# Hybrid attention layer: index dots, scores and value products from float32r splits to plain float32, two heads on the halves of the array

## The chip, the core and the metric

The kernel runs on one NeuronCore of a Trainium2 chip. The metric is the time of one execution in microseconds of device time; of several runs the median stands. One execution is also recorded by the hardware profiler; its span runs from the first to the last instruction of the program.

## What is computed

The reference is one decoder layer over 512 tokens of width 1024, all in float32. It is cut here to what the change touches.

```python
mod = silu(c) @ w_ada + b_ada                       # six vectors of 1024
h = modulate(x, norm1_g, shift1, scale1)
q, k, v, qi, ki, wi, u_pool, g_attn, g_pool = split_cols(h @ w_in, IN_SIZES)
q, k = rms_norm(q per head), rms_norm(k per head)   # 8 heads of 64
qi = qi.reshape(B, S, 4, 64) * 64 ** -0.5;  wi = wi * 4 ** -0.5
# per block of 128 queries:
ilog = einsum('bqhd,bsd->bqhs', qi, ki)             # index dots, 4 index heads
iscore = einsum('bqhs,bqh->bqs', relu(ilog), wi)    # causal; -inf behind the query
sel = top_k(iscore, 128)
s = q . k[sel] * 64 ** -0.5 - slope[h] * dist       # scores
p = softmax(s)
attn = einsum('bhqk,bqkhd->bqhd', p, v[sel])        # value products
y_attn = attn @ w_attn_br
y_pool = multiscale_pool(u_pool) @ w_pool_br
x = x + gate1 * ((sigmoid(g_attn) * y_attn + sigmoid(g_pool) * y_pool) @ w_out)
x = x + gate2 * conv_ffn(modulate(x, norm2_g, shift2, scale2))
```

## The kernel before

Every engine runs its own list of instructions, written out by hand; semaphores order the engines against each other. Activations lie transposed, channels on partitions and the 512 tokens along the free axis.

**Split products.** An operand is split into a high part, rounded to float32r, and a low part, the rest (`THREE`, L65). A product is then three float32r matmuls: high by high, high by low, low by high. For weights ScalarE writes the high part (L734) and GpSimd the low part (L652); TensorE runs the 16 products of the high weights (L1487) and then the 8 of the low weights (L1496) of one 128-column chunk over 1024 channels. `product` (L1512) does both.

**Index stage.** For each of the four query chunks (L1645 on), TensorE runs the high products, one index group, the low products and a second index group; `index_dots` (L1620) is called for chunks 1 to 3, which are query blocks of 256, 384 and 512 keys. A group takes two index heads, `e` 0 on partitions 0 to 63 and `e` 1 on 64 to 127, into the banks `SC[0]` and `SC[1]`, three float32r matmuls each in the order product, head. ScalarE takes the relu (L783), VectorE the weighted sum. `squares` (L1635) sums squares for the norm of queries and keys by float32 matmuls of two columns.

**Selection.** VectorE takes 16 rounds of max and replace (`top_rounds`, L1212), beside products of the pooling inputs, values and keys on TensorE. `v_turn` and `k_turn` (L1657, L1667) transpose values and key roots. `k_normed` (L1265) leaves the normed keys in `kraw`; `k_high` (L825) and GpSimd's `k_low` (L686) split them into `kT`.

**Attention.** There are 32 steps, one for each head and block of 128 queries; `step_of` (L74) takes two heads by turns and the blocks in the order of 128, 512, 256 and 384 keys. In slot `t` TensorE does, in this order: the scores of steps `t` and `t` + 1 where `t` is even (L1723, one group as in the index stage, three float32r matmuls for each head), the transposes of the probabilities of step `t` - 3 (L1735), half of a filler, and the value products of step `t` - 4 (L1756). The fillers (`FILLERS`, L60) are products that don't depend on attention: a `gp` or `ga` chunk has 16 high and 8 low matmuls of 512 columns, a `pb` chunk 8 and 4; the even slot runs the high ones, the odd slot the low ones. VectorE adds the distance term to the scores (L1319), makes the bias (L1323) and scales the probabilities (L1330); ScalarE takes the exponential (L922) and copies the transposed probabilities (L930); VectorE subtracts that copy to get the low part (`low_of`, L1175, its instruction is L1176). Value products of a step with n key tiles are 3n matmuls of 128 columns into 64 partitions of a head bank, always 0 to 63. When a head is finished (`finished`, L80), ScalarE and VectorE write its high and low part into `qT`, which the output products `ab` read.

**After attention** come the output projection, the second norm and the gated MLP; their lines are not touched. `gate_sums` (L1585, its matmuls at L1589) holds two plain float32 products of 512 columns in each call.

Of the kernel before, what the change touches and what calls it, by code (L numbers as in the profile page):

```python
# [79 lines left out]
def finished(t):  # L80

    pair, e = divmod(t - 2 * NT - 3, 2 * NT)
    return (pair, e) if pair >= 0 and e < 2 else None


def filler(t):
# [7 lines left out]
    "qi": ("in", C_QI, KD, "dve", 2), "kw": ("in", C_KI, KD, "dve", 1), "q": ("in", C_Q, KD, "dve", 2),  # L94
# [119 lines left out]
def build_layer(nc, x, c, w_ada, b_ada, norm1_g, w_in, q_norm_g, k_norm_g, w_attn_br, w_pool_grp, pool_scale,  # L214
# [17 lines left out]
    with ExitStack() as ctx:  # L232
# [56 lines left out]

        qT = arena("qT", [P, 2, KA, S], F32R, 0)  # L290
        kT = arena("kT", [P, 2, KA, S], F32R, 16)
        vS = arena("vS", [P, NT, 2, H, HD], F32R, 32)
# [4 lines left out]
        qiT = arena("qiT", [P, 2, 2, S], F32R, 64)  # L297
        kiT = arena("kiT", [P, 2, S], F32R, 72)
# [16 lines left out]
        pT = arena("pT", [P, 2, 2, S], F32R, 80)  # L315
# [93 lines left out]
        k_hi = sem("k_hi")  # L409
        k_lo = sem("k_lo")  # L410
# [9 lines left out]
        v_hi = sem("v_hi")  # L420
        v_lo = sem("v_lo")
# [13 lines left out]
        pt_hi = sem("pt_hi")  # L435
        pt_lo = sem("pt_lo")
# [182 lines left out]
        def _(pool):  # L619
# [66 lines left out]
            def k_low(m):  # L686
                pool.wait_ge(k_hi, m + 1)
                pool.tensor_tensor(kT[:, 1, m, :], kraw[:, m, :], kT[:, 0, m, :].bitcast(F32),
                                   ALU.subtract).then_inc(k_lo, 1)

# [28 lines left out]
        def _(act):  # L719
# [55 lines left out]
            me.did(act.activation(kiT[0:HD, 0, :], b[0:HD, :], ACT.Copy), part_hi)  # L775
            me.did(act.activation(kiT[HD:P, 0, :], b[0:HD, :], ACT.Copy), part_hi)
# [14 lines left out]
            for m in range(KA):  # L791
                for k in index_steps(m)[:3]:
                    index_relu(k)
                chunk(("q", m))
                squared(m, ("q", m))
                me.did(act.activation(qT[:, 0, m, :], bank(("q", m))[:, :], ACT.Copy, scale=qgain[:, 0:1]), part_hi)
                for k in index_steps(m)[3:]:
                    index_relu(k)

            def v_high(m):  # L800
                act.wait_ge(v_t, m + 1)
                me.did(act.activation(vS[:, :, 0, 2 * m:2 * m + 2, :],
                                      PT[m % 2][:, :].rearrange("p (t h d) -> p t h d", t=NT, h=2), ACT.Copy), v_hi)
# [20 lines left out]

            def k_high(m):  # L825
                act.wait_ge(kn_ok, m + 1)
                me.did(act.activation(kT[:, 0, m, :], kraw[:, m, :], ACT.Copy), k_hi)
# [31 lines left out]
            v_high(0)  # L859
            v_raw(2)  # L860
            v_high(1)
            v_raw(3)
            v_high(2)
            k_raw(0)
            v_high(3)
# [13 lines left out]
            k_high(0)  # L879
            mixed(KA - 1)  # L880
            k_high(1)

            def alibi_terms(t):

                h, i = step_of(t)
                n = (i + 1) * P
                if t == 0:
                    act.wait_ge(sel_ok, NT - 1)
                if t >= 2:
# [5 lines left out]
            k_high(2)  # L895
            k_high(3)
# [11 lines left out]
            for t in range(SLOTS):  # L908
                if finished(t) is not None:
                    m, e = finished(t)  # L910
                    act.wait_ge(pv_ok, t - 4)
                    me.did(act.activation(qT[e * HD:(e + 1) * HD, 0, m, :], HEADS[e][0:HD, :], ACT.Copy), head_hi)
# [12 lines left out]
                if 3 <= t < STEPS + 3:  # L925
                    n = (step_of(t - 3)[1] + 1) * P
                    act.wait_ge(prob_t, t - 2)
                    if t >= 5:
                        act.wait_ge(pv_ok, t - 4)
                    me.did(act.activation(pT[:, (t - 3) % 2, 0, 0:n], PT[(t - 3) % 2][:, 0:n], ACT.Copy), pt_hi)  # L930
# [118 lines left out]
        def _(dve):  # L1049
# [128 lines left out]
            for m in range(2):  # L1178
                dve.wait_ge(part_hi, m + 1)
                low_of(qiT[:, 1, m, :], bank(("qi", m))[:, :], qiT[:, 0, m, :], drained["dve"])  # L1180
            mod_rows(3, 2)
            mod_rows(3, 3)
            dve.wait_ge(part_hi, 4)
            b = bank(("kw", 0))
            me.did(dve.tensor_tensor(kiT[HD:P, 1, :], b[0:HD, :], kiT[0:HD, 0, :].bitcast(F32), ALU.subtract))
            low_of(kiT[0:HD, 1, :], b[0:HD, :], kiT[0:HD, 0, :], drained["dve"])
# [37 lines left out]
            for n in range(KA):  # L1224
                for k in index_steps(n)[:3]:
                    index_sum(k)

                dve.wait_ge(part_hi, 4 + n + 1)
                me.did(dve.scalar_tensor_tensor(out=qT[:, 1, n, :], in0=bank(("q", n))[:, :], scalar=qgain[:, 0:1],
                                                in1=qT[:, 0, n, :].bitcast(F32), op0=ALU.mult, op1=ALU.subtract),  # L1230
                       drained["dve"])
# [4 lines left out]
            def v_low(m):  # L1236
                dve.wait_ge(v_hi, m + 1)
                low_of(vS[:, :, 1, 2 * m:2 * m + 2, :], PT[m % 2][:, :].rearrange("p (t h d) -> p t h d", t=NT, h=2),
                       vS[:, :, 0, 2 * m:2 * m + 2, :], v_lo)

            def mixed(g):
                dve.wait_ge(part_hi, 4 + KA + g + 1)
# [37 lines left out]
            for m in range(3):  # L1280
                top_rounds(1)
                v_low(m)
            v_low(3)
# [29 lines left out]
            for t in range(SLOTS):  # L1313
# [18 lines left out]
                if 3 <= t < STEPS + 3:  # L1332
                    n = (step_of(t - 3)[1] + 1) * P
                    slot = (t - 3) % 2
                    dve.wait_ge(pt_hi, t - 2)
                    low_of(pT[:, slot, 1, 0:n], PT[slot][:, 0:n], pT[:, slot, 0, 0:n], pt_lo)
                if finished(t) is not None:
                    m, e = finished(t)
                    r = slice(e * HD, (e + 1) * HD)
                    dve.wait_ge(head_hi, 2 * m + e + 1)  # L1340
                    low_of(qT[r, 1, m, :], HEADS[e][0:HD, :], qT[r, 0, m, :], head_lo)
# [138 lines left out]
        def _(pe):  # L1480
# [139 lines left out]
            def index_dots(n):  # L1620
# [36 lines left out]
            def v_turn(m):  # L1657
# [3 lines left out]
                if m >= 2:  # L1661
                    pe.wait_ge(v_lo, m - 1)
# [4 lines left out]
            def k_turn(m):  # L1667
                pe.wait_ge(kroot_ok, m + 1)
                if m >= 2:
                    pe.wait_ge(v_lo, m + 1)  # L1670
# [39 lines left out]
            for t in range(SLOTS - 1):  # L1710
                if t < STEPS and t % 2 == 0:

                    h, i = step_of(t)
                    if t % (2 * NT) == 0:
                        pe.wait_ge(k_lo, h // 2 + 1)
                    if t == 0:
                        pe.wait_ge(kn_ok, 2)
                    else:
                        pe.wait_ge(logit_ok, t)
                    for a, b in THREE:  # L1720
                        for e in range(2):
                            r = slice(e * HD, (e + 1) * HD)
                            mm = pe.matmul(SC[e][:, 0:(i + 1) * P], qT[r, a, h // 2, i * P:(i + 1) * P],  # L1723
                                           kT[r, b, h // 2, 0:(i + 1) * P], start=(a, b) == (0, 0), stop=a == 1)
                            if a == 1:
                                mm.then_inc(score, 1)
                if 3 <= t < STEPS + 3:
# [4 lines left out]
                    else:  # L1732
                        pe.wait_ge(pt_lo, t - 4)
# [10 lines left out]
                if 4 <= t < STEPS + 4:  # L1744
                    h, i = step_of(t - 4)
                    pe.wait_ge(pt_lo, t - 3)


                    if t - 4 == 1:
                        who, n = drained_count[max(k for k in range(sch.chunk[FILLERS[0]]) if sch.bank[k] == 2)]  # L1750
                        pe.wait_ge(drained[who], n)
                    if (t - 4) % (2 * NT) < 2 and h >= 2:
                        pe.wait_ge(head_lo, h - 1)
# [7 lines left out]
            pe.wait_ge(head_lo, H)  # L1761
# [118 lines left out]
```

## Time and profile before

| | |
|---|---|
| median of 3 runs | 760.2 us (758.97 to 760.69) |
| the profiled execution, its time | 759.43 us |
| the profiled execution, its span | 757.7 us |
| TensorE busy | 738.3 us, 97% of the span |
| VectorE, ScalarE, GpSimd busy | 401.8, 309.7, 312.7 us |

Busy time of TensorE is the time in which some matmul is under way; matmuls are pipelined and their ends are modelled, so a busy TensorE can still be held up. In the chain of waits, which is followed back from the last instruction, a piece lasts from the end of the one before it to its own end; that makes the pieces of TensorE the real cost of a group of matmuls, where durations of single matmuls overlap. A line such as L1487 belongs to a helper and is used by several stages, so it is read together with its window.

### The profile page before, as it was taken

What the parts mean: (1) busy time and instruction counts of PE and PEld (TensorE: products, weight loads), DVE (VectorE), ACT (ScalarE), POOL (GpSimd) and SP (SyncE); (2) the same over time, 40 slices, a digit from 0 to 9 for tenths busy, and PEclk for the clock granted to TensorE, in tenths of its full rate; (3) what the DMA queues carried; (4) which work ended last, traced back from release to release, by engine and by line L of the source; (5) the groups of instructions that cost most, each with busy time, mean ns of one, the idle gap of its engine ahead of it and who ended that gap; (6) DMA issues with size and microseconds to landing.
All of it is one profiled execution on the core that took longest, in us unless ns stands there. A gap on an engine that the chain in (4) does not pass through costs nothing.

```text
span 757.7 us, 9706 instructions
## 1 busy us (share of the span) xinstructions
PE 738.3 (97%) x3648; PEld 601.3 (79%) x3648; DVE 401.8 (53%) x733; ACT 309.7 (41%) x505; POOL 312.7 (41%) x165
## 2 busy tenths in 40 slices
PE   4989999999999999999999999999999999999997
PEld 3367788888788878888899888888788888888886
DVE  2598699973666782774685435464443433004002
ACT  4234423346665763334455343434434343212120
POOL 1035348454523232547422444443444444443431
PEclk9979999999999999999999999999999999999999
DMA  8996411311131113644328433323323322233401
GB/s 326 381 339 219 171 56 56 112 56 56 57 112 57 58 55 102 257 164 128 101 88 273 112 112 111 91 77 111 101 68 110 112 97 70 84 112 111 137 4 55
DMA packets 83997, 92.77 MB, mean 122 GB/s; under 512 B 2035, under 2 KB 66287, under 8 KB 83951
## 3 DMA queue, kind: packets, MB, share of 16 engines
q1 hardware_dynamic: 82719, 87.43, 35.6%
q10 hardware_dynamic: 1232, 4.72, 1.7%
q8 instruction: 29, 0.48, 0.3%
q14 instruction: 17, 0.14, 0.1%
HBM read 90.05 MB, written 2.10 MB: 122 GB/s over the span
## 4 chain that ended last, share of the span: by engine, by line
PE 88%; DVE 5%; DMA 2%; SPq 2%; issue 2%; ACT 1%; ACTq 0%; DVEq 0%
PE bank L1487 39%; PE bank L1507 21%; PE bank L1496 20%; DMA ada<-in_w_ada_dram 2%; SPq L561 1%; PE bank L1529 1%; PE bank L1723 1%; PE bank L1756 1%; DVE logit L1319 1%; PE bank L1641 1%; PE bank L1581 1%; PE bank L1735 1%; DVE prob L1330 1%; PE bank L1630 1%; DVE hT L1144 1%
## 5 line engine op out<-in xcount | busy, mean ns | idle before, releaser
L652 POOL TENSOR_TENSOR wsplit<-stage,wsplit 128x1024 fp32r<-128x1024 f32 (+1 forms) x120 | 275.6, 2300 | 394.2 <-ACT wsplit L734 386.6
L1487 PE MATMUL bank<-hT,wsplit 128*128 128x512 f32 (+1 forms) x1264 | 292.5, 384 | 0.0
L1487 PEld LDWEIGHTS bank<-hT,wsplit 128*128 128x128 f32 x1264 | 229.7, 188 | 45.7 <-issue 0.8
L734 ACT ACTIVATE wsplit<-stage 128x1024 fp32r<-128x1024 f32 (+1 forms) x120 | 119.8, 1001 | 276.7 <-PE bank L1496 191.8
L1496 PE MATMUL bank<-hT,wsplit 128*128 128x512 f32 (+1 forms) x632 | 152.7, 384 | 0.0
L1496 PEld LDWEIGHTS bank<-hT,wsplit 128*128 128x128 f32 x632 | 114.8, 188 | 23.1 <-issue 0.6
L1507 PE MATMUL bank<-wsplit,guT 128*128 128x512 f32 x528 | 119.8, 389 | 0.0
L1507 PEld LDWEIGHTS bank<-wsplit,guT 128*128 128x128 f32 x528 | 99.2, 188 | 20.5
L1445 DVE SCALAR_TENSOR_TENSOR yb<-bank,conv,yb 128x511 f32<-128x511 f32 (+1 forms) x44 | 33.0, 749 | 64.5 <-ACT yb L1024 63.8
L1445 DVE SCALAR_TENSOR_TENSOR ya<-bank,conv,ya 128x511 f32<-128x511 f32 (+1 forms) x44 | 33.0, 749 | 59.7 <-ACT ya L1024 58.9
L1380 DVE TENSOR_TENSOR tmp_last<-bank,gate_row 128x512 f32<-128x512 f32 x8 | 5.5, 688 | 101.7 <-PE bank L1507 101.7
L922 ACT ACTIVATE prob<-logit,sbias,stat 128x128 f32<-128x128 f32 (+3 forms) x32 | 20.9, 654 | 28.2 <-DVE sbias L1323 24.4
L1176 DVE TENSOR_TENSOR pT<-bank,pT 128x128 fp32r<-128x128 f32 (+3 forms) x32 | 15.7, 489 | 26.0 <-ACT pT L930 26.0
L1330 DVE TENSOR_SCALAR prob<-prob,sinv 128x128 f32<-128x128 f32 (+3 forms) x32 | 24.2, 756 | 1.1
L1220 DVE MATCH_REPLACE8 work<-top,work 128x256 f32<-128x256 f32 (+2 forms) x45 | 24.0, 543 | 0.0
L1507 PE MATMUL bank<-wsplit,merged 128*128 128x512 f32 x96 | 22.5, 394 | 0.0
L1217 DVE MAX8 top<-work 128x8 f32<-128x256 f32 (+2 forms) x45 | 22.2, 549 | 0.5
L1756 PEld LDWEIGHTS bank<-pT,vS 128*64 128x64 f32 x240 | 18.7, 135 | 4.7 <-DVE pT L1176 0.9
L1507 PE MATMUL bank<-own,merged 128*128 128x512 f32 x96 | 22.5, 392 | 0.0
L1096 DVE SCALAR_TENSOR_TENSOR macc_early<-ada_early,csil,macc_early 128x1024 f32<-128x1024 f32 x14 | 22.1, 1576 | 0.5
L1507 PEld LDWEIGHTS bank<-wsplit,merged 128*128 128x128 f32 x96 | 18.0, 188 | 4.2 <-issue 0.5
L1507 PEld LDWEIGHTS bank<-own,merged 128*128 128x128 f32 x96 | 17.9, 188 | 3.6
(190 smaller groups left out, 767.3 us busy)
## 6 DMA issues: line engine op xcount, KB each, us to landing
stage<-in_w_up_dram SPq DMA_DIRECT2D x44, 512.0 KB, 5.1
stage<-in_w_in_dram SPq DMA_DIRECT2D x17, 1024.0 KB, 5.3
stage<-in_w_down_dram SPq DMA_DIRECT2D x10, 1024.0 KB, 5.1
ada_early<-in_w_ada_dram SPq DMA_DIRECT2D x8, 1024.0 KB, 10.3
ada<-in_w_ada_dram SPq DMA_DIRECT2D x7, 1024.0 KB, 12.3
ada_mid<-in_w_ada_dram ACTq DMA_DIRECT2D x4, 1024.0 KB, 8.4
stage<-in_w_out_dram SPq DMA_DIRECT2D x4, 1024.0 KB, 5.7
ada_last<-in_w_ada_dram SPq DMA_DIRECT2D x4, 1024.0 KB, 10.5
```

The source lines that it names most:

```text
L652: pool.tensor_tensor(unit_split(n, 1), unit_source(n), unit_split(n, 0).bitcast(F32), ALU.subtract).then_inc(low, 1)
L734: me.did(act.activation(unit_split(n, 0), unit_source(n), ACT.Copy), high)
L922: me.did(act.activation(prob[:, t % 3, 0:n], logit[:, t % 2, 0:n], ACT.Exp, bias=sbias[:, t:t + 1], scale=stat[:, 2, r:r + 1], accum_out=s ...
L1096: me.did(dve.scalar_tensor_tensor(out=acc[:, :], in0=row, scalar=csil[:, k:k + 1], in1=acc[:, :], op0=ALU.mult, op1=ALU.add), mod_sum)
L1217: found = [me.did(dve.max(top8[:, i, :], row_of(src, i))) for i in range(1, NT)]
L1220: me.did(dve.match_replace(out=row_of(work, i), in_to_replace=top8[:, i, :], in_values=row_of(src, i), imm_value=TAKEN))
L1330: me.did(dve.tensor_scalar(prob[:, (t - 1) % 3, 0:n], prob[:, (t - 1) % 3, 0:n], sinv[:, t - 1:t], None, ALU.mult), prob_ok)
L1445: me.did(dve.scalar_tensor_tensor(out=y[:, m % 2, back:], in0=bank((kind, m))[:, 0:S - back], scalar=w, in1=y[:, m % 2, back:], op0=ALU.mu ...
L1487: pe.matmul(out_bank[:, tokens], hi[:, k, :], rhs[:, part, k, tokens], start=k == 0 and part == 0, stop=False)
L1496: mm = pe.matmul(out_bank[:, tokens], lo[:, k, :], rhs[:, 0, k, tokens], start=False, stop=k == nk - 1)
L1507: mm = pe.matmul(out_bank[:, :], rows_of[:, a, k0 + r, t * P:(t + 1) * P], unit_split(n, b)[:, r, :], start=first and r == 0 and (a, b) == ...
L1756: mm = pe.matmul(HEADS[h % 2][0:HD, i * P:(i + 1) * P], vS[:, j, a, h, :], pT[:, t % 2, b, j * P:(j + 1) * P], start=j == 0 and (a, b) == ...
```

## The change

Index queries and keys, queries and keys, values and probabilities are no longer split. Each dot is one plain float32 product in place of three float32r products.

- `qiT`, `kiT`, `vS` and `pT` become single float32 arrays; `query` holds the queries, and the scores read the normed keys from `kraw`. `kT` goes, with its copies (ScalarE) and subtractions (GpSimd).
- Index dots and scores keep two heads on the two row halves; the program issues one float32 matmul for head 0 and one for head 1.
- Value products run in odd slots only, two steps (both heads of a pair for one block) together, by turns of head for each key tile; head `e` goes to partitions 64`e` to 64`e` + 63 of one bank, so on the two column halves. The probabilities have three buffers in place of two.
- Finished heads are written as a pair, 128 partitions at once.
- The banks of `qi`, `kw` and `q` are released by ScalarE's copy, no longer by VectorE's subtraction.

```diff
@@ SOURCES
-    "qi": ("in", C_QI, KD, "dve", 2), "kw": ("in", C_KI, KD, "dve", 1), "q": ("in", C_Q, KD, "dve", 2),
+    "qi": ("in", C_QI, KD, "act", 2), "kw": ("in", C_KI, KD, "act", 1), "q": ("in", C_Q, KD, "act", 2),
@@ GpSimd
-            k_low(0)
-            k_low(1)
             through(("gp", 2))
-            k_low(2)
-            k_low(3)
@@ ScalarE
-                me.did(act.activation(qiT[:, 0, m, :], bank(("qi", m))[:, :], ACT.Copy), part_hi)
+                me.did(act.activation(qiT[:, m, :], bank(("qi", m))[:, :], ACT.Copy), drained["act"])
...
-                    m, e = finished(t)
-                    act.wait_ge(pv_ok, t - 4)
-                    me.did(act.activation(qT[e * HD:(e + 1) * HD, 0, m, :], HEADS[e][0:HD, :], ACT.Copy), head_hi)
+                    m = finished(t)
+                    act.wait_ge(pv_ok, 2 * NT * (m + 1))
+                    me.did(act.activation(qT[:, 0, m, :], HEADS[m % 2][:, :], ACT.Copy), head_hi)
...
-                    me.did(act.activation(pT[:, (t - 3) % 2, 0, 0:n], PT[(t - 3) % 2][:, 0:n], ACT.Copy), pt_hi)
+                    me.did(act.activation(pT[:, (t - 3) % 3, 0:n], PT[(t - 3) % 2][:, 0:n], ACT.Copy), pt_ok)
@@ VectorE
-                if 3 <= t < STEPS + 3:
-                    n = (step_of(t - 3)[1] + 1) * P
-                    slot = (t - 3) % 2
-                    dve.wait_ge(pt_hi, t - 2)
-                    low_of(pT[:, slot, 1, 0:n], PT[slot][:, 0:n], pT[:, slot, 0, 0:n], pt_lo)
@@ TensorE, index dots
-                for a, b in THREE:
-                    for e in range(2):
-                        r = slice(e * HD, (e + 1) * HD)
-                        mm = pe.matmul(SC[e][:, 0:(i + 1) * P], qiT[r, a, h // 2, i * P:(i + 1) * P],
-                                       kiT[r, b, 0:(i + 1) * P], start=(a, b) == (0, 0), stop=a == 1)
-                        if a == 1:
-                            mm.then_inc(i_dot, 1)
+                for e in range(2):
+                    r = slice(e * HD, (e + 1) * HD)
+                    pe.matmul(SC[e][:, 0:(i + 1) * P], qiT[r, h // 2, i * P:(i + 1) * P], kiT[r, 0:(i + 1) * P],
+                              start=True, stop=True).then_inc(i_dot, 1)
@@ TensorE, scores
-                    for a, b in THREE:
-                        for e in range(2):
-                            r = slice(e * HD, (e + 1) * HD)
-                            mm = pe.matmul(SC[e][:, 0:(i + 1) * P], qT[r, a, h // 2, i * P:(i + 1) * P],
-                                           kT[r, b, h // 2, 0:(i + 1) * P], start=(a, b) == (0, 0), stop=a == 1)
-                            if a == 1:
-                                mm.then_inc(score, 1)
+                    for e in range(2):
+                        r = slice(e * HD, (e + 1) * HD)
+                        pe.matmul(SC[e][:, 0:(i + 1) * P], query[r, h // 2, i * P:(i + 1) * P],
+                                  kraw[r, h // 2, 0:(i + 1) * P], start=True, stop=True).then_inc(score, 1)
@@ TensorE, value products
-                if 4 <= t < STEPS + 4:
-                    h, i = step_of(t - 4)
-                    pe.wait_ge(pt_lo, t - 3)
+                if t % 2 and 5 <= t < STEPS + 4:
+                    h, i = step_of(t - 5)
+                    m = h // 2
+                    pe.wait_ge(pt_ok, t - 3)
...
                     for j in range(i + 1):
-                        for a, b in THREE:
-                            mm = pe.matmul(HEADS[h % 2][0:HD, i * P:(i + 1) * P], vS[:, j, a, h, :],
-                                           pT[:, t % 2, b, j * P:(j + 1) * P],
-                                           start=j == 0 and (a, b) == (0, 0), stop=j == i and a == 1)
-                    mm.then_inc(pv_ok, 1)
+                        for e in range(2):
+                            mm = pe.matmul(HEADS[m % 2][e * HD:(e + 1) * HD, i * P:(i + 1) * P],
+                                           vS[:, j, h + e, :], pT[:, (t - 5 + e) % 3, j * P:(j + 1) * P],
+                                           start=j == 0, stop=j == i)
+                            if j == i:
+                                mm.then_inc(pv_ok, 1)
```

## Rows read from the trace of the kernel before

**Rows 1.** The page: TensorE's busy time and share, the clock granted in 40 slices.
```profile
PE 738.3 (97%) x3648; PEld 601.3 (79%) x3648; DVE 401.8 (53%) x733; ACT 309.7 (41%) x505; POOL 312.7 (41%) x165
...
PEclk9979999999999999999999999999999999999999
```

**Rows 2.** Waits of TensorE (PE) and its weight loads: total us, times, longest.
```profile
PE bank L1548 <- DMA xtok<-in_x_dram: 6.0, 1, 6.0
...
PE bank L1723 <- DVE smax L1319: 0.9, 3, 0.4
...
PEld bank L1756 <- DVE pT L1176: 0.9, 3, 0.4
```

**Rows 3.** Windows: length, then busy us of PE, PEld, DVE, ACT, POOL.
```profile
72.00:98.00 26.00, 26.00 (x138) 19.80 (x137) 19.10 (x26) 11.13 (x21) 7.21 (x3) 1.00 0.48 164
113.00:147.00 34.00, 34.00 (x157) 28.13 (x156) 33.59 (x90) 10.50 (x16) 24.26 (x17) 1.00 0.23 65
192.00:300.00 108.00, 107.09 (x718) 87.51 (x717) 69.67 (x196) 67.97 (x155) 32.65 (x19) 1.00 0.22 69
300.00:342.00 42.00, 42.00 (x187) 34.79 (x186) 29.58 (x27) 15.44 (x23) 23.60 (x12) 1.00 0.59 213
```

**Rows 4.** Chain of waits, index stage: start us, us, what; x counts matmuls.
```profile
71.29 0.55 PE bank L1630 x6
71.83 2.07 PE bank L1496 x8
...
79.23 0.72 PE bank L1630 x6
...
87.46 0.90 PE bank L1630 x6
...
96.07 1.81 PE bank L1496 x8
```

**Rows 5.** Chain of waits, attention: scores L1723, value products L1756, transposes L1735.
```profile
183.47 0.48 PE bank L1723 x6
...
196.52 0.59 PE bank L1723 x6
...
211.52 0.36 PE bank L1756 x6
211.88 0.35 PE bank L1735 x3
...
214.42 0.90 PE bank L1723 x6
215.31 0.48 PE bank L1735 x3
...
276.59 0.72 PE bank L1723 x6
...
281.57 0.72 PE bank L1756 x12
```

**Rows 6.** Chain of waits: undisturbed float32r products and two float32 products.
```profile
113.35 3.63 PE bank L1487 x16
...
358.72 1.72 PE bank L1589 x4
```

**Rows 7.** Groups by line and form: shapes, count, busy us, mean ns of one.
```profile
L1756 PE MATMUL bank<-pT,vS 128*64 128x128 f32 x240 | 19.5, 223 | 0.0
```

**Rows 8.** Groups by form on other engines: the dearest subtractions that go.
```profile
L688 POOL TENSOR_TENSOR kT<-kraw,kT 128x512 fp32r<-128x512 f32 x4 | 5.1, 1290 | 10.8 <-ACT kT L827 10.8
L1176 DVE TENSOR_TENSOR pT<-bank,pT 128x512 fp32r<-128x512 f32 x8 | 5.5, 688 | 4.4 <-ACT pT L930 4.4
```

More of the change, by code:

```diff
@@ L80, in finished @@
 def finished(t):
-    pair, e = divmod(t - 2 * NT - 3, 2 * NT)
-    return (pair, e) if pair >= 0 and e < 2 else None
+    pair, r = divmod(t - 2 * NT - 4, 2 * NT)
+    return pair if pair >= 0 and r == 0 else None
 def filler(t):
@@ L288, in build_layer @@
                       for j, n in enumerate((2 * q, 2 * q + 1))] for q in range(KD // 2)]
+        query = arena("query", [P, KA, S], F32, 0)
         qT = arena("qT", [P, 2, KA, S], F32R, 0)
-        kT = arena("kT", [P, 2, KA, S], F32R, 16)
-        vS = arena("vS", [P, NT, 2, H, HD], F32R, 32)
+        vS = arena("vS", [P, NT, H, HD], F32, 32)
         kraw = arena("kraw", [P, KA, S], F32, 24)
@@ L296, in build_layer @@
         wgrp = arena("wgrp", [P, KA, P], F32, 62)
-        qiT = arena("qiT", [P, 2, 2, S], F32R, 64)
-        kiT = arena("kiT", [P, 2, S], F32R, 72)
+        qiT = arena("qiT", [P, 2, S], F32, 64)
+        kiT = arena("kiT", [P, S], F32, 72)
         vraw = arena("vraw", [P, 2, S], F32, 93)
@@ L313, in build_layer @@
         ypool = arena("ypool", [P, KD, S], F32, 64)
-        pT = arena("pT", [P, 2, 2, S], F32R, 80)
+        pT = arena("pT", [P, 3, S], F32, 80)
         logit = arena("logit", [P, 2, S], F32, 93)
@@ L419, in build_layer @@
         v_t = sem("v_t")
-        v_hi = sem("v_hi")
-        v_lo = sem("v_lo")
+        v_ok = sem("v_ok")
         w_step = sem("w_step")
@@ L434, in build_layer @@
         prob_t = sem("prob_t")
-        pt_hi = sem("pt_hi")
-        pt_lo = sem("pt_lo")
+        pt_ok = sem("pt_ok")
         pv_ok = sem("pv_ok")
@@ L774, in _ @@
             me.did(act.activation(wiT[0:IH, :], b[HD:HD + IH, :], ACT.Copy), wi_row)
[L775 to L776 removed]
+            me.did(act.activation(kiT[0:HD, :], b[0:HD, :], ACT.Copy))
+            me.did(act.activation(kiT[HD:P, :], b[0:HD, :], ACT.Copy), drained["act"])
             def index_relu(n):
@@ L795, in _, with v_kept @@
                 squared(m, ("q", m))
-                me.did(act.activation(qT[:, 0, m, :], bank(("q", m))[:, :], ACT.Copy, scale=qgain[:, 0:1]), part_hi)
+                me.did(act.activation(query[:, m, :], bank(("q", m))[:, :], ACT.Copy, scale=qgain[:, 0:1]),
+                       drained["act"])
                 for k in index_steps(m)[3:]:
                     index_relu(k)
-            def v_high(m):
+            def v_kept(m):
                 act.wait_ge(v_t, m + 1)
-                me.did(act.activation(vS[:, :, 0, 2 * m:2 * m + 2, :],
-                                      PT[m % 2][:, :].rearrange("p (t h d) -> p t h d", t=NT, h=2), ACT.Copy), v_hi)
+                me.did(act.activation(vS[:, :, 2 * m:2 * m + 2, :],
+                                      PT[m % 2][:, :].rearrange("p (t h d) -> p t h d", t=NT, h=2), ACT.Copy), v_ok)
             def v_raw(m):
@@ L858, in _ @@
             v_raw(1)
-            v_high(0)
+            v_kept(0)
             v_raw(2)
-            v_high(1)
+            v_kept(1)
             v_raw(3)
-            v_high(2)
+            v_kept(2)
             k_raw(0)
-            v_high(3)
+            v_kept(3)
             mixed(0)
@@ L888, in alibi_terms @@
                     act.wait_ge(sel_ok, NT - 1)
+                    act.wait_ge(kn_ok, 1)
                 if t >= 2:
@@ L1176, in low_of @@
                 me.did(dve.tensor_tensor(out_ap, full, hi.bitcast(F32), ALU.subtract), signal)
-            for m in range(2):
-                dve.wait_ge(part_hi, m + 1)
-                low_of(qiT[:, 1, m, :], bank(("qi", m))[:, :], qiT[:, 0, m, :], drained["dve"])
             mod_rows(3, 2)
             mod_rows(3, 3)
[L1183 to L1186, printed above, removed]
             dve.wait_ge(wi_t, 1)
@@ L1226, in _ @@
                     index_sum(k)
[L1228 to L1231, printed above, removed]
                 for k in index_steps(n)[3:]:
@@ L1279, in _ @@
             pool_mean(3)
[L1280 to L1283, printed above, removed]
+            top_rounds(3)
             for m in range(2):
@@ L1661, in v_turn @@
                 if m >= 2:
-                    pe.wait_ge(v_lo, m - 1)
+                    pe.wait_ge(v_ok, m - 1)
                 for t in range(NT):
@@ L1669, in k_turn @@
                 if m >= 2:
-                    pe.wait_ge(v_lo, m + 1)
+                    pe.wait_ge(v_ok, m + 1)
                 for t in range(NT):
@@ L1714, in _ @@
                     if t % (2 * NT) == 0:
[L1715 to L1718, printed above, removed]
+                        pe.wait_ge(kn_ok, max(h // 2 + 1, 2))
+                    if t:
                         pe.wait_ge(logit_ok, t)
-                    for a, b in THREE:
-                        for e in range(2):
-                            r = slice(e * HD, (e + 1) * HD)
-                            mm = pe.matmul(SC[e][:, 0:(i + 1) * P], qT[r, a, h // 2, i * P:(i + 1) * P],
-                                           kT[r, b, h // 2, 0:(i + 1) * P], start=(a, b) == (0, 0), stop=a == 1)
-                            if a == 1:
-                                mm.then_inc(score, 1)
+                    for e in range(2):
+                        r = slice(e * HD, (e + 1) * HD)
+                        pe.matmul(SC[e][:, 0:(i + 1) * P], query[r, h // 2, i * P:(i + 1) * P],
+                                  kraw[r, h // 2, 0:(i + 1) * P], start=True, stop=True).then_inc(score, 1)
                 if 3 <= t < STEPS + 3:
@@ L1732, in _ @@
                     else:
-                        pe.wait_ge(pt_lo, t - 4)
+                        pe.wait_ge(pt_ok, t - 4)
                     for j in range(i + 1):
@@ L1743, in _ @@
                         sch.unit[name], bank(name), mix if name[0] == "pb" else hT)
-                if 4 <= t < STEPS + 4:
-                    h, i = step_of(t - 4)
-                    pe.wait_ge(pt_lo, t - 3)
-                    if t - 4 == 1:
+                if t % 2 and 5 <= t < STEPS + 4:
+                    h, i = step_of(t - 5)
+                    m = h // 2
+                    pe.wait_ge(pt_ok, t - 3)
+                    if t - 5 == 2 * NT:
                         who, n = drained_count[max(k for k in range(sch.chunk[FILLERS[0]]) if sch.bank[k] == 2)]
                         pe.wait_ge(drained[who], n)
-                    if (t - 4) % (2 * NT) < 2 and h >= 2:
-                        pe.wait_ge(head_lo, h - 1)
+                    if (t - 5) % (2 * NT) == 0 and m >= 2:
+                        pe.wait_ge(head_lo, m - 1)
                     for j in range(i + 1):
-                        for a, b in THREE:
-                            mm = pe.matmul(HEADS[h % 2][0:HD, i * P:(i + 1) * P], vS[:, j, a, h, :],
-                                           pT[:, t % 2, b, j * P:(j + 1) * P],
-                                           start=j == 0 and (a, b) == (0, 0), stop=j == i and a == 1)
-                    mm.then_inc(pv_ok, 1)
+                        for e in range(2):
[4 more added lines that the diff above has]
+                                mm.then_inc(pv_ok, 1)
             low_products(sch.unit[FILLERS[-1]], bank(FILLERS[-1]), hT)
-            pe.wait_ge(head_lo, H)
+            pe.wait_ge(head_lo, KA)
             for m in range(0, KD, 2):
```

29 lines of the change are left out of this document (6 added, 23 removed).

## The prediction

> **What bounds the kernel now.** I read the page's busy shares first: TensorE is busy for 97% of the span and its clock is granted in full in every slice but the third, ahead of the changed code [rows 1]. A busy TensorE may still be waiting, so next come its waits. After the start (6.0 us on x) the longest that touches the changed code is 0.9 us, three times the score group of L1723 waiting for VectorE; the weight loads of the value products wait another 0.9 us for the split probabilities [rows 2]. The windows by stage say the same: in the index stage (72 to 98 us), the selection stage (113 to 147) and the stage behind attention (300 to 342) TensorE is busy for the whole window, in attention (192 to 300) for 107.09 of 108.00 us. VectorE is nearly full at 113 to 147 (33.59 of 34), yet nobody on TensorE waits for it there [rows 3]. So this change is priced as TensorE time. What it takes off VectorE, ScalarE and GpSimd can return at most the waits just named.
>
> **What a dot group costs now.** A group is two heads on the two row halves, three float32r products each, six matmuls. In the chain of waits it takes 0.55, 0.72 and 0.90 us at 256, 384 and 512 columns in the index stage [rows 4], and 0.48, 0.59, 0.72 and 0.90 us at 128 to 512 in attention [rows 5]. From 384 to 512 columns it grows by 0.18 us. An unsplit stream of 512-column products takes 3.63 us for 16, 227 ns each [rows 6], so 128 columns are 53 ns, up to 57 with what each matmul adds; three passes one after another make 0.16 to 0.17 us and six would make over 0.32. The halves therefore work side by side. What is left of 0.90 after three times 0.213 us is 0.26 us of fixed cost, 0.04 of it the 14 ns per matmul by which 227 exceeds 213. The switch to row halves also costs those behind it: the eight products after an index group take 2.07 us against 1.81 undisturbed [rows 4], three transposes take 0.48 us behind scores against 0.35 behind value products [rows 5]. That stays.
>
> **What float32 costs.** L1589 has two float32 products of 512 columns; they appear as four matmuls in 1.72 us [rows 6]. One product is thus two matmuls of 430 ns, each at two cycles a column (512 x 2 / 2.4 GHz = 427 ns). A float32 product costs four passes where the three float32r products cost three.
>
> **Dots after.** The program issues head 0 whole, then head 1. The two matmuls of one product use the same half and can't overlap; the second one of head 0 can run beside the first one of head 1. That makes three turns of two cycles a column: six passes in time, against three now. With the fixed cost at 0.23 us (0.26 less the float32r extra, plus 0.01 for the float32 one) a group takes 0.55, 0.87, 1.19 and 1.51 us at 128 to 512 columns, 4.12 in sum against 2.69 now. Four head pairs: 4 x 1.43 = **+5.7 us**. In the index stage the three sizes come twice: 2 x (3.57 - 2.17) = **+2.8 us**. Nothing covers either, because TensorE has no slack there [rows 3]. The bounds are two turns if both heads overlap wholly and four if they don't overlap at all; they are rivals below.
>
> **Value products after.** Now 240 matmuls, 12 in 0.72 us and 6 in 0.36 us, 60 ns each from the first on [rows 5, 7]: 14.4 us, heads one after another. Afterwards 80 float32 products make 160 matmuls of 128 columns at 430 / 4 = 107.5 ns. In a chain head 0, head 0, head 1, head 1, head 0 and so on, each half's second matmul overlaps the other half's first, so a group of n key tiles takes 2n + 1 turns. For n = 1 to 4 that is 24 turns, times four head pairs 96 x 107.5 ns = 10.3 us: **-4.1 us**. Weight loads don't bind: at the present 60 ns each, 160 make 9.6 us. The unknown is whether using both column halves costs an entry as the row halves do. The lower end is 0, as for the 64-column matmuls of today, whose first is as quick as the rest; the upper end is the 0.23 us of a dot group, 16 groups, +3.7 us. I take 0, because the same 64-column operands on 128 rows are the nearest row.
>
> By the Trainium skill, TensorEngine Tiling, Key Properties, a change of tiling mode drains the array, and column halves are a mode of their own. Row halves agree with that here (the 0.26 us); today's 64-column products show no such entry, and whether they already run in that mode no row here tells. By this rule the sum would be the second rival's.
>
> **What goes from the other engines.** VectorE loses the subtractions of L1176 and L1229 for index queries, keys, queries, values and probabilities; the dearest, 8 of 688 ns at 512 columns, are part of 32 for probabilities. GpSimd loses four of 1290 ns at L688 [rows 8], past which its split of later weights moves up; ScalarE loses the four copies that fed them. Eight head copies and eight subtractions become four of each. None is on TensorE's path except for the two waits of 0.9 us. The probabilities lose the subtraction between their copy and the value products, and these start up to a slot later, with a third buffer. So I take back the 0.9 us, half of the two waits; 0 and 1.8 are the bounds. The remaining half I leave since VectorE's scaling of the probabilities stays in the loop to the next scores. The new waits are loose. The value products wait for a copy that was transposed a slot earlier, with at least a half filler in between; behind them TensorE queues the next scores. Head copies wait for the whole pair, and ScalarE's next exponential stands behind that, but its scores come later on TensorE anyway. At the end, one 128-row copy and one subtraction lie beside the last eight filler products (1.8 us) as now. Banks of qi, kw and q are released by ScalarE, earlier than before. No DMA is moved.
>
> **Sum.** +2.8 + 5.7 - 4.1 - 0.9 = **+3.5 us**. The profiled execution took 759.4 us (span 757.7 and 1.7 around it), so 762.9 by it; it lies 0.8 below the median of 760.2, which gives **763.7 us**. With its own bounds (wait relief 1.8 to 0, fixed cost up to 0.03 either way per group) this case reaches from 762 to 765.5.
>
> **Rivals.**
> - *Both heads overlap wholly (faster).* If the first matmul of head 1 starts with the first of head 0, a dot group takes two turns: 0.23 us plus four passes, 0.48 (no gain below today's, loads bind), 0.66, 0.87 and 1.08 us. Scores +1.6, index dots +0.9, value products 80 turns = 8.6 us, -5.8, waits -0.9: -4.2, so 756.0 us. It decides from the point where the queue gets both first halves before a second half. For it: float32r neighbours overlap today. Against it: today's neighbours are on different halves in program order, while a float32 product's two matmuls follow each other in L1589. Chance 0.11. The Trainium skill, TensorE: Matmul & The Clock Gate, Part 3 (the span model), lets matmuls on different tiles of the array start some 4 ns apart, which would speak for this rival; the float32r groups agree with it, no run so far shows it for float32.
> - *Column halves cost an entry.* +3.7 us on the forecast: 767.4 us. For it: row halves do. Chance 0.2.
> - *Column halves run one after another.* Value products take 160 turns, 17.2 us, +2.8 instead of -4.1, with or without that entry: 770.6 to 774.3 us. For it: no row shows column halves at once. Chance 0.13.
> - *Row halves don't overlap in float32.* Dots take four turns: scores +10.0, index +4.7, total +9.7 with overlapping columns: 769.9; with serial columns as well 776.8. Against it: they overlap in float32r. Chances 0.05 and 0.04.
> - *No visible effect*, the lost overlap being paid back by waits that I don't see: 760. Chance 0.04.
>
> **How the numbers follow.** The forecast has 0.43, and 763.7 us is its time. With the column entry, serial columns and serial rows it makes 0.81; the range from 759.5 to 774.3 holds these and the case of no effect, and leaves out the faster rival and the case with nothing overlapping. A difference of 0.2%, 1.5 us, is about what a measurement can tell here. Faster: the first rival, and a little of the forecast's low tail, 0.13. Same, 758.7 to 761.7: no effect and the rest of that tail, 0.09. Slower 0.78.
>
> **What would show it.** Score groups: 0.55 to 1.51 us would be three turns, 1.08 at 512 two, 1.94 four. Value groups of four key tiles: about 0.97 us, 0.86 if wholly parallel, 1.72 if serial; a first matmul some 0.2 us late would be the entry. The waits of TensorE on VectorE at L1319 and on the probabilities should shrink; stages from 113 to 183 us and from the output projection on should keep their length. Wrong would be the whole account if TensorE showed a new wait in attention of over 3 us.

## The result and the profile after

The changed kernel takes 756.3 us (median of 11 runs, 755.65 to 759.5), the kernel before in the same rounds 761.06 us (11 runs). The ratio is 0.995, with a 95% interval of 0.9936 to 0.9964: faster by some 0.5%, where the prediction had 763.7 against 760.2, slower. The profiled execution took 756.19 us with a span of 754.4, against 759.43 and 757.7. The medians differ by 4.8 us and the profiled executions, both at a mean granted clock of 0.993, by 3.2: part of the rest is likely the clock, since in later rounds the kernel before took 758.3 to 759.8 us at 0.993 and 760.3 to 762.8 at 0.989 or 0.991, and ten of the eleven runs of the changed kernel had 0.993.

TensorE's busy time fell with the span; its share and its clock did not change, see [rows 1]. The page:

```profile
PE 734.7 (97%) x3524; PEld 588.0 (78%) x3524; DVE 375.3 (50%) x685; ACT 304.5 (40%) x497; POOL 309.2 (41%) x161
...
PEclk9979999999999999999999999999999999999999
```

The same stages in windows (length, busy us of PE, PEld, DVE, ACT, POOL); attention and what follows are taken 4 us earlier than in [rows 3], since it ends earlier:

```profile
72.00:98.00 26.00, 26.00 (x126) 18.47 (x124) 18.41 (x23) 10.66 (x20) 7.20 (x3) 1.00 0.48 170
113.00:147.00 34.00, 34.00 (x157) 28.10 (x157) 33.55 (x92) 10.51 (x16) 24.39 (x17) 1.00 0.22 65
192.00:296.00 104.00, 104.00 (x607) 76.63 (x606) 48.17 (x160) 64.11 (x151) 30.78 (x17) 1.00 0.19 62
296.00:338.00 42.00, 42.00 (x187) 34.79 (x186) 28.71 (x26) 16.14 (x23) 22.53 (x12) 1.00 0.58 213
```

TensorE is now busy for the whole of attention, and VectorE has 48 us there in place of 70. No wait of TensorE is left from 183 to 300 us; the two of [rows 2] in attention are gone.

The groups are read from the chain of waits (start us, us, what). Index dots are now L1585, with four matmuls a group; [rows 4] answer:

```profile
70.72 0.63 PE bank L1585 x4
...
78.77 0.85 PE bank L1585 x4
...
87.25 1.06 PE bank L1585 x4
```

Scores are L1673, value products L1705; [rows 5] answer. The last line is the first output product, where attention ends:

```profile
183.56 0.42 PE bank L1673 x4
...
200.64 0.37 PE bank L1705 x4
201.01 0.85 PE bank L1673 x4
...
205.44 1.02 PE bank L1705 x16
...
213.08 0.59 PE bank L1705 x8
213.67 1.06 PE bank L1673 x4
...
220.82 0.81 PE bank L1705 x12
221.63 0.63 PE bank L1673 x4
...
295.57 1.82 PE bank L1443 x8
```

So a group of 512 columns takes 1.06 us, not the 1.51 of three turns; a value group of four key tiles takes 1.02, not 0.97. The account by terms, each from these rows and those of before:

| term | predicted | measured | from |
|---|---|---|---|
| index dots | +2.8 us | +0.7 | 2 x (2.54 - 2.17) |
| scores | +5.7 | +1.1 | 4 x (2.96 - 2.69) |
| value products | -4.1 | -3.2 | 4 x 2.79 - 14.4 |
| waits in attention | -0.9 | -1.2 | what is left of the attention stage |
| sum | +3.5 | -2.6 | |

Attention runs from the first score group to the first output product: from 183.47 to 298.87 us before, 115.40 us, and from 183.56 to 295.57 after, 112.01: -3.4. The span fell by 3.3 us; the 0.6 beyond the sum lie ahead of the index stage, which began at 71.29 and at 70.72 us. They are not put down to the change: three profiles of the changed kernel alone have that stage begin between 70.72 and 71.60 us, and all profiles below between 70.4 and 72.4. Behind attention both kernels need the same 458.8 us.

### The profile page after: what moved, and what is told of

The parts are those of the page before. It is cut to its first block, busy times and chain, and to the rows that moved or that the text cites. A ratio compares the mean times of both kernels' runs of the same rounds, so it can differ in the third digit from the quotient of the medians.

```text
span 754.4 us, 9393 instructions
## 1 busy us (share of the span) xinstructions
PE 734.7 (97%) x3524; PEld 588.0 (78%) x3524; DVE 375.3 (50%) x685; ACT 304.5 (40%) x497; POOL 309.2 (41%) x161
## 4 chain that ended last, share of the span: by engine, by line
PE 94%; DMA 2%; SPq 2%; DVE 2%; issue 0%; ACT 0%; DVEq 0%; ACTq 0%
PE bank L1443 42%; PE bank L1463 21%; PE bank L1452 21%; DMA ada<-in_w_ada_dram 2%; PE bank L1673 2%; PE bank L1683 1%; PE bank L1705 1%; PE bank L1485 1%; SPq L557 1%; PE bank L1594 1%; PE bank L1537 1%; PE bank L1585 1%; DVE hT L1125 1%; PE bank L1739 1%; PE bank L1490 0%; PE bank L1545 0%
## 5 line engine op out<-in xcount | busy, mean ns | idle before, releaser
L1281 DVE CUSTOM_DVE_ANT_0 logit<-logit,bank 128x128 f32<-128x128 f32 (+3 forms) x32 | 15.5, 483 | 41.3 <-PE bank L1673 38.2
L1077 DVE SCALAR_TENSOR_TENSOR macc_early<-ada_early,csil,macc_early 128x1024 f32<-128x1024 f32 x14 | 23.9, 1707 | 0.6
L1292 DVE TENSOR_SCALAR prob<-prob,sinv 128x128 f32<-128x128 f32 (+3 forms) x32 | 19.8, 620 | 1.1
L1157 DVE TENSOR_TENSOR guT<-ya,guT 128x512 fp32r<-128x512 f32 x22 | 19.2, 873 | 0.7 <-ACT guT L1011 0.7
```

The source lines that it names most:

```text
L1077: me.did(dve.scalar_tensor_tensor(out=acc[:, :], in0=row, scalar=csil[:, k:k + 1], in1=acc[:, :], op0=ALU.mult, op1=ALU.add), mod_sum)
L1157: me.did(dve.tensor_tensor(out_ap, full, hi.bitcast(F32), ALU.subtract), signal)
L1292: me.did(dve.tensor_scalar(prob[:, (t - 1) % 3, 0:n], prob[:, (t - 1) % 3, 0:n], sinv[:, t - 1:t], None, ALU.mult), prob_ok)
```

## Experiments

Two questions: why do the dots need two turns and not three, and where do the waits go. Each kernel below is the changed one but for the edit shown; stage lengths are read from its chain of waits as above.

**Both heads on one half.**

```diff
                     for e in range(2):
-                        r = slice(e * HD, (e + 1) * HD)
+                        r = slice(0, HD)
```

> The scores of both heads are computed from head 0's rows, so both lie on row half 0; head 1's scores are left out. Theory A (the two heads take two turns because they lie on different halves and each half works through its own products): a score group now takes four turns, 0.23 us plus eight passes: 0.66, 1.08, 1.51 and 1.94 us at 128 to 512 columns against 0.42, 0.63, 0.85 and 1.06 measured after the change; 16 groups give +8.9 us, about 765 us. Theory B (plain float32 products overlap whatever half they use): groups stay at 0.42 to 1.06 us and the time at 756.

Measured 764.62 us in one run. The chain's score groups:

```profile
183.20 0.64 PE bank L1673 x4
189.50 1.91 PE bank L1673 x4
197.21 1.06 PE bank L1673 x4
202.12 1.49 PE bank L1673 x4
```

These are four turns, and attention is 8.6 us longer. Theory B falls: the overlap of the changed kernel hangs on the two halves.

**Head 0 in two pieces, then head 1 in two pieces; and in turns.**

```diff
-                    for e in range(2):
+                    half = (i + 1) * P // 2
+                    for e, part in ((0, 0), (0, 1), (1, 0), (1, 1)):
                         r = slice(e * HD, (e + 1) * HD)
+                        c = slice(part * half, (part + 1) * half)
...
```

> Each head's scores come in two products of half the columns; program order head 0 left, head 0 right, head 1 left, head 1 right. Theory A (each half of the rows has its own order; only products on the same half wait for each other): both halves work at once, four turns of half the columns, so a group of 512 columns stays near 1.07 us, of 256 near 0.65. Theory C (only neighbours in program order are run as a pair, their first matmuls before their second ones): head 0 left alone, then head 0 right with head 1 left, then head 1 right alone: six turns of half the columns, 1.50 us at 512. Theory D (the prediction's strict order, first and second matmul of each product one behind the other): seven turns, 1.72 us at 512.

> Control for the pieces: the same four products in the order head 0 left, head 1 left, head 0 right, head 1 right. Theories A and C: four turns of half the columns, about 1.07 us at 512 columns (1.06 unsplit) plus a few ns for each further matmul. Theory D: three turns for each pair, with one overlap between the pairs, five turns, 1.30 us.

The pieces in turns are ordered (0, 0), (1, 0), (0, 1), (1, 1). One run each, 758.57 and 757.49 us. Score groups with head 0 whole ahead of head 1:

```profile
184.72 0.60 PE bank L1675 x8
191.02 1.07 PE bank L1675 x8
197.91 0.65 PE bank L1675 x8
202.41 0.86 PE bank L1675 x8
```

In turns they take 0.59, 1.06, 0.65 and 0.85 us. Only at 128 columns do pieces cost more than whole products (0.42). The order of the four products makes no difference, so neither C (1.50 us at 512 with head 0 whole ahead) nor D (1.72, and 1.30 in turns) holds. Four matmuls of head 0 stand ahead of head 1's first one in the program, and head 1 does not wait for them: the group of 512 columns shown has its first matmul start at 190.954 us and head 1's first at 190.968.

**Heads of unequal pieces.**

```diff
-                    for e in range(2):
+                    whole = (i + 1) * P
+                    for e, c in ((0, slice(0, whole)), (1, slice(0, whole // 2)), (1, slice(whole // 2, whole))):
...
```

> Head 0's scores as one product, head 1's as two of half the columns, in the order head 0, head 1 left, head 1 right; the widths tell the matmuls of the two heads apart in the record. At 512 columns: theory A: head 1's four matmuls of 256 start some 215 ns apart and run beside head 0's two of 512 that start 427 ns apart; the second one of 256 starts before the second one of 512; the group takes about 1.07 us. Theory C: the second matmul of 256 starts together with the second one of 512, the last two follow: about 1.28 us. Theory D: both of 512 start before any of 256; about 1.5 us.

Measured 758.63 us in one run, and 1.06 us for a group of 512 columns. Groups by form of a stretch of 0.5 us that begins with such a group (191.30 to 191.80 us; columns as in [rows 7]), with one filler product at its edge left out:

```profile
L1674 PE MATMUL bank<-kraw,query 64*128 64x256 f32 x2 | 0.7, 428 | 0.0
L1674 PE MATMUL bank<-kraw,query 64*128 64x512 f32 x1 | 0.7, 693 | 0.0
```

By then two matmuls of head 1 (256 columns) have started, at 191.31 and 191.63 us, and one of head 0 (512); the second one of head 0 starts at 191.84. That is theory A: head 1's second matmul starts 0.2 us before head 0's second, though head 0's product is issued first. "Issued first" is read from the kernel: the trace has the starts, not the queue, so no run shows where between program and array the order changes.

**Value products of one head after the other, on their column halves.**

```diff
-                    for j in range(i + 1):
-                        for e in range(2):
+                    for e in range(2):
+                        for j in range(i + 1):
```

> The value products of head 0 for all key tiles first, then those of head 1, each still on its own column half. Theory A (each half has its own order): groups as in the changed kernel, 0.37, 0.59, 0.81 and 1.02 us for one to four key tiles. Theory C (only neighbours in program order run as a pair): only the last product of head 0 and the first of head 1 overlap: 14 turns and the entry at four key tiles, 1.67 us; 6 turns at two, 0.81 us; the time near 760.

Measured 761.08 us in one run, and between the theories:

```profile
202.34 0.37 PE bank L1705 x4
207.14 1.51 PE bank L1705 x16
215.27 0.59 PE bank L1705 x8
223.01 1.07 PE bank L1705 x12
```

One and two key tiles cost what they cost in turns (0.37 and 0.59); three cost 1.07 against 0.81, four 1.51 against 1.02. The loss is 0.26 us, 2.4 turns of 107.5 ns, where six matmuls of head 0 stand ahead, and 0.49 us, 4.6 turns, where eight do; none where four do. The starts in the trace say more: in each of the 12 groups of two to four key tiles head 1's first matmul starts 6 to 14 ns behind a matmul of head 0 that leaves exactly three of head 0 to start: the first of four, the third of six, the fifth of eight. So head 1 gets past three waiting matmuls of head 0, not past more.

**Both heads on columns 0 to 63.**

```diff
-                            mm = pe.matmul(HEADS[m % 2][e * HD:(e + 1) * HD, i * P:(i + 1) * P],
+                            mm = pe.matmul(HEADS[m % 2][0:HD, i * P:(i + 1) * P],
...
```

> Value products of both heads go to partitions 0 to 63 of the bank, summed; the second head's part of the output is left out. The matmuls are as many and as wide as in the changed kernel. Theory A with the entry (column halves work side by side, and using them costs an entry of about 0.16 us): a group of n key tiles takes 4n turns of 107.5 ns without entry: 0.43, 0.86, 1.29 and 1.72 us against 0.37, 0.59, 0.81 and 1.02; in sum 17.2 against 11.2 us, about 762 us. If the 0.16 us belong to something else (float32 weights of 64 columns, or the first semaphore), the groups are 0.16 us longer than that. Theory B (no overlap through halves): groups unchanged.

Measured 768.36 us in one run, 6 more than expected: 2.6 of them in the groups below (19.8 against 17.2 us), 1.5 in the clock of one stretch (last section). The index stage begins 1.0 us later than in the changed kernel's first profile. The head copies, which read the lower half for both heads, are done in two pieces there, and TensorE waits 0.7 us for the last of them at the end of attention.

```profile
203.22 0.58 PE bank L1708 x4
208.22 1.89 PE bank L1708 x16
216.73 1.02 PE bank L1708 x8
224.90 1.45 PE bank L1708 x12
```

4, 8, 12 and 16 turns make 0.43, 0.86, 1.29 and 1.72 us; each group has 0.15 to 0.17 more. So column halves do overlap, and the entry of 0.16 us is there with a single half too. It goes with float32 products of 64 columns, not with the use of two halves; the float32r ones of 64 columns had none [rows 5]. On one half the unsplit value products cost 19.8 us against 14.4 split: it is the second half that makes them cheaper, not float32.

**One part alone.** The value products of the change in the kernel before, and the unsplit dots with the value products of before:

```diff
@@ values_only, values_again: kernel before, dots left split
-                if 4 <= t < STEPS + 4:
+                if t % 2 and 5 <= t < STEPS + 4:
...
@@ dots_only: changed kernel, value products and pT as before
-                if t % 2 and 5 <= t < STEPS + 4:
+                if 4 <= t < STEPS + 4:
...
```

> The kernel before with the value products of the change alone (float32, column halves, no split of probabilities and values); index dots and scores stay split float32r. Theory A (TensorE is the bound; terms add): against the changed kernel the scores give back 1.1 us and the index dots 0.7, so about 754.4 us where the change has 756.2; ratio to before about 0.993. Rival E (the gain comes from what VectorE, GpSimd and ScalarE lost by unsplit queries and keys): about 757 to 758 us, behind the changed kernel.

> The changed kernel with the value products of before (split float32r, one head after another, VectorE's subtraction of the probabilities with TensorE waiting for it). Theory A (terms add): index +0.7 and scores +1.1 us with no gain: 1.8 us over before, less whatever of the waits the unsplit queries and keys relieve, 760.5 to 762 us. Rival E (unsplit queries and keys are what gains): 757 to 758 us, faster than before.

> The changed kernel once more, to compare the three others with on the same chip: 756.2 us, ratio to before 0.995 in all theories.

| kernel | median us | ratio to before (95%) | index stage | attention |
|---|---|---|---|---|
| before | 759.31 | 1 | 20.00 us | 115.40 us |
| changed, again | 756.53 | 0.9944 (0.9925 to 0.9964) | 20.70 | 112.01 |
| values alone | 756.82 | 0.9941 (0.9918 to 0.9963) | 19.95 | 110.98 |
| dots alone | 760.64 | 1.0005 (0.9989 to 1.0020) | 20.69 | 115.91 |

The ratios are not quotients of the medians (756.53 to 759.31 would be 0.9963), and the kernel before ran at mixed clocks. At a clock of 0.993 the runs of these rounds average 758.8 us (before, 13 runs), 756.6 (changed, 6) and 760.4 (dots alone, 10); the values alone average 754.5 at 0.992 (3). So the dots alone cost 1.5 us, and rival E falls; by stage it is +0.7 and +0.5, so their +1.1 in the scores shows only in part, perhaps because the rest took up waits (not shown). The values alone shorten the index stage by 0.75 and attention by 1.04 us more than the whole change does, as theory A has it, and their profiled span is 752.8 us. Their median doesn't show it. Repeated:

> The kernel before with the value products of the change alone, once more, beside the changed kernel on the same chip. In the profiles its index stage is 0.75 us and its attention 1.04 us shorter than the changed kernel's, everything else the same. Theory A (terms add, TensorE bound): 1.8 us below the changed kernel where the granted clock is the same, so about 754.5 us. Rival H (its repeated runs show no gain over the changed kernel because their clock is granted less): 756 to 757.

> The changed kernel for that comparison: 756.2 to 756.5 us in both theories.

Medians 757.2 (ratio 0.9941, 0.9921 to 0.9960) and 757.35 us (0.9959, 0.9942 to 0.9977), so H came nearer by the median, though the stages of values alone are again 19.95 and 110.97 us. Runs of one kernel at a mean clock of 0.987 to 0.991 average 1 to 4 us more than its runs at 0.992 or 0.993, and 10 of the 16 runs of the values alone had the lower clock; those at 0.992 took 753.8 to 755.1 us, while the changed kernel at 0.993 took 755.9 to 758.0 in these rounds. That the values alone beat the whole change is thus shown by stage and at nearly equal clock, not by the medians.

**VectorE's subtraction kept.**

```diff
+                if 3 <= t < STEPS + 3:
+                    n = (step_of(t - 3)[1] + 1) * P
+                    dve.wait_ge(pt_ok, t - 2)
+                    me.did(dve.tensor_tensor(rest[:, t % 2, 0:n], PT[(t - 3) % 2][:, 0:n], pT[:, (t - 3) % 3, 0:n],
+                                             ALU.subtract), rest_ok)
...
-                    pe.wait_ge(pt_ok, t - 3)
+                    pe.wait_ge(rest_ok, t - 3)
```

> The changed kernel with VectorE's subtraction of the probabilities put back (into a scratch buffer that nobody reads), and TensorE's transposes and value products waiting for it as before. Theory F (about 1.9 us of the gain are waits that went with this subtraction): 757.5 to 758.2 us, waits of TensorE in attention come back. Rival G (the waits went because the value products come a slot later in pairs, with a third buffer; the subtraction itself is covered): unchanged, 756.2, no wait of TensorE in attention.

The transposes of the probabilities wait for `rest_ok` in the same way. Measured 759.71 us, ratio 0.9994 (0.9978 to 1.0009): the whole gain is gone (759.7 on average at a clock of 0.993, against 758.8 before). Attention is 114.39 us, 2.4 longer, while the index stage stays at 20.69. The span is 3.5 us longer; the other 1.1 lie behind VectorE's last instruction, and no run shows why. Waits of TensorE:

```profile
PE bank L1712 <- DVE rest L1299: 1.5, 3, 0.7
...
PE bank L1680 <- DVE smax L1283: 0.3, 1, 0.3
```

L1712 are the value products, L1680 the scores. Theory F holds in kind, with a size that was too low; G falls. The change as a whole pays only because the subtraction goes that it makes needless.

## Why the prediction was wrong, step by step

- *TensorE's time is what counts* was right: the stages not touched kept their length, and each term is found in its own stage.
- *Four passes in place of three* was right: one half alone takes 1.91 us at 512 columns, four turns of 0.43 and 0.2 fixed.
- *"The second one of head 0 can run beside the first one of head 1. That makes three turns"* is the step that failed. It took the order of the program for the order of the array. Within the reach found above the two halves each go through their own matmuls, so both heads' first matmuls run together and then both second ones: two turns, 1.06 us at 512 columns, where this step had three, 1.51. It priced scores and index dots at +8.5 us; they cost +1.8. Two turns is what the faster rival said (756.0 us, chance 0.11), with the wrong reason for it: it asked for another order in the queue, and the runs with pieces show that the order doesn't matter within four matmuls. That its time lies so near the measured 756.3 is luck: its sum is -4.2 where the account has -2.6, and it starts from a median of only three runs. The row that I set against it, L1589 [rows 6], has its two matmuls on the same full array and could not speak to it.
- *Entry of the value products taken at 0* failed as well. The nearest row had the same shape but float32r; in float32 the 64-column product enters with 0.16 us, 16 groups, 2.4 to 2.6 us. The second rival had such an entry, but put it down to the use of both halves. Wholly parallel turns (8.6 us, -5.8) and the entry make the -3.2 measured, by chance near my -4.1.
- *Waits -0.9* was mis-sized: -1.2 in the account, within the bounds. Kept in the new order, the subtraction costs 2.4 us of attention, beyond my 1.8, perhaps because a pair of steps then waits for it, which no run shows.
- The Trainium skill, TensorE: Matmul & The Clock Gate, Part 3, was named beside the rival: matmuls on different tiles overlap from some 4 ns after each other. The trace agrees for float32: the first matmuls of the two heads of a score group start 6 to 7 ns apart, and groups take two turns. The same part of the Trainium skill says that matmuls start strictly in program order; the uneven pieces differ, and the measurement decides. The Trainium skill, TensorEngine Tiling, Key Properties, has a change of tiling mode drain the array. That could be the 0.16 us at the entry of the float32 value products, but the float32r ones of the same 64 columns had no entry, so no run here shows it.

The range (759.5 to 774.3) missed the time because I gave the parallel halves 0.11. The forecast and the two rivals that I gave more, the column entry and the serial columns, all carry the same wrong +8.5 us for the dots.

## What to carry to other kernels

Matmuls on different halves of the array overlap even if the program issues one half's work first, so long as no more than four matmuls of one half stand ahead of the other half's first in the program (no loss at four, 0.26 us at six); beyond that, alternate them. A plain float32 product on each of two halves costs four passes for two heads, a split float32r product on two halves three: so unsplit the products that don't share the array yet and put them on both halves, above all where the split stands in the way of TensorE, and leave split those that share it already (the dots alone cost 1.5 us). Split float32r value products on the two column halves, which by the same count would take three passes for two heads, were not run. Price a matmul from a row of its own type and width, since the entry differs between float32 and float32r.

## What the runs showed of the hardware that was not expected

Matmuls on different halves start out of the order in which the program issues them, with a reach of three that have not started: no loss at four ahead, 0.26 us at six, 0.49 at eight (two key tiles to four, above).

The clock fell in mid-run in two of the profiles, both times behind the same matmuls. In the profile of the values alone, repeated, the chain of waits from 97 us on:

```profile
97.04 1.81 PE bank L1480 x8
98.85 0.79 PE bank L1625 x8
99.64 1.78 PE bank L1565 x16
101.42 5.38 PE bank L1471 x16
106.81 1.83 PE bank L1480 x8
108.64 1.46 PE bank L1565 x14
```

and windows of 1 us (the granted clock is the third value from the end):

```profile
100.00:101.00 1.00, 1.00 (x11) 1.00 (x10) 1.00 (x3) 0.57 (x2) 0.84 (x1) 1.00 0.00 0
...
102.00:103.00 1.00, 1.00 (x4) 0.80 (x3) 0.97 (x4) 0.00 (x0) 0.92 (x3) 0.50 0.00 0
...
104.00:105.00 1.00, 1.00 (x4) 0.80 (x3) 1.00 (x5) 0.00 (x0) 0.00 (x0) 0.50 1.03 330
...
106.00:107.00 1.00, 1.00 (x6) 0.82 (x5) 1.00 (x3) 0.00 (x0) 0.00 (x0) 1.00 0.81 273
```

L1625 sums squares into 2 columns, L1565 sums into 1 column: 24 such matmuls in 2.6 us, through which the granted clock stays at 1.00, the level of 2.4 GHz. Behind them it goes to 0.50, the level of 1.2 GHz, and back, and 16 products take 5.38 us where undisturbed they take 3.63 [rows 6]. The run with both heads on one column half has the same place at 5.14 us, with 0.50 from 102 to 104 us. Of the 3.0 us by which this profile is longer than the first one of the values alone, about half is lost here; the rest lies ahead of the index stage. The same matmuls stand in every kernel here, and in the other profiles the clock does not fall there; what decides in which run it falls is open and was not tried.
